# Regrouping the weight blocks and the product order of a two-tile transformer trunk

### Which function is being tuned?

```
for i in range(DEPTH):                       # 2 layers, x is (4, 4096, 1024)
    h = rmsnorm(x, pre_mix_g[i])
    proj = h @ w_in[i] + b_in[i]             # 5120 wide: z, u, v, gate a, gate b
    z = proj[..., :1024]
    u, v = split(gelu(proj[..., 1024:3072]))
    ga, gb = split(sigmoid(proj[..., 3072:]))
    # pooling: trailing means over 2, 4, 8, 16 tokens (one window per 256 channels) minus z,
    # a 256x256 map per group, a scale per channel
    ya = pool_mixer(z, pool_w[i], pool_scale[i]) @ w_pa[i]
    # v normed over its channels, mixed within chunks of 128 tokens by a triangular matrix per head
    yb = (u * (W_s @ layernorm(v) + b_s)) @ w_pb[i]
    x = x + rmsnorm((ga * ya + gb * yb) @ w_o[i], post_mix_g[i])
    f = square(relu(rmsnorm(x, pre_ffn_g[i]) @ w_ff1[i])) @ w_ff2[i]
    x = x + rmsnorm(f, post_ffn_g[i])
    x = x + rmsnorm(sigmoid(x @ w_ple_gate[i]) * (p[i] @ w_ple_proj[i]), post_ple_g[i])
```

### What does the change do?

The blocks are taken two or three at a time: u, u and the first half of z; v, v and the first half of gate a; the second half of z, gate a's second half and gate b's first; gate b's second half, the pooled map and a's first half; and so on through ff1 and ff2 in turns of 3, 3, 2 and 2, 3, 3. The gating product of the mixing matrix moves from gate a to gate b. The statistics of v are turned into scale and shift for both tiles in one instruction of each kind. The first tile is loaded in four parts, and its norm comes before that of the halo. The load and masking of the mixing matrix go to another unit behind tile A's last stage, and its product with ones into the next layer. The scheduler holds a switch of ScalarE's function table back for 400 ns of its modelled time.

```diff
+HOLD_NS = 400.0
...
-                    t = max(free[k], min(o.ready for o in ps))
+                    def may(o):
+                        if o.table is None or o.table == table:
+                            return o.ready
+                        return max(o.ready, table_end + HOLD_NS)
+                    t = max(free[k], min(may(o) for o in ps))
...
+                        if may(o) > t:
                             continue
...
+        def load_first():
+            for d in range(4):
+                P.dma("sp", "f%d" % d, lambda e, d=d: e.dma_start(
+                    out=SA.X[:, 2 * d:2 * d + 2, :], in_=xT[:, 2 * d:2 * d + 2, HALO - 16:HALO + TT]), 2000.0,
+                    writes=SA.rX[2 * d:2 * d + 2])
+            P.dma("sp", "xh", lambda e: e.dma_start(out=XH, in_=xT[:, :, 0:HALO]), 2000.0, writes=rXH)
+            w_issue(SA.rX[4:6])
+            load_x(SB, 1)
+            for _ in range(NWBUF - 1):
+                w_issue(rXH)
...
+            rw[0] = (wsf, rwsf)
...
+
+        def sgu_setup2(l):
+            wsf, rwsf = rw[0]
...
+            def z_half(self, b, half):
+                S = self.S
+
+                def evac(fi, bks):
+                    slot = S.zn % S.zslots
+                    S.zn += 1
+                    w = COLS - S.zoff
+                    b0 = slot * w * 4
+                    self.pool_chunk(half * 4 + fi, S.flat(6, b0, w), S.rr(6, b0, b0 + w * 4), bks)
+                yield from self.fm(b, self.h, self.rh, 8, evac, cbl=self.zcbs)
+                w_done(S)
...
+            def in_half(self, b, unit, func, table, bcol, half, after=None):
                 S, l = self.S, self.l
-                a, b = self.r
-                for half in range(2):
-                    def evac(fi, bks, half=half):
-                        fc = half * 4 + fi
-                        col = l * 32 + bcol + fc
-                        P.op("act", act_ns(self.n, True, 1), lambda e: e.activation(
-                            out=sv(S.u(unit, fc, a, b), self.cbs), in_=ps(bks, self.cbs), func=func,
-                            bias=BIN[:, col:col + 1]), reads=[rPS[bk] for bk in bks] + [rC], writes=[S.rU[unit][fc]],
-                            table=table)
-                    af = None if after is None else (lambda fi, half=half: after(half * 4 + fi))
-                    yield from self.fm(bs[half], self.h, self.rh, 8, evac, after=af)
-                    w_done(S)
+                x0, x1 = self.r
+
+                def evac(fi, bks):
+                    fc = half * 4 + fi
+                    col = l * 32 + bcol + fc
+                    P.op("act", act_ns(self.n, True, 1), lambda e: e.activation(
+                        out=sv(S.u(unit, fc, x0, x1), self.cbs), in_=ps(bks, self.cbs), func=func,
+                        bias=BIN[:, col:col + 1]), reads=[rPS[bk] for bk in bks] + [rC], writes=[S.rU[unit][fc]],
+                        table=table)
+                yield from self.fm(b, self.h, self.rh, 8, evac, kouter=(unit == 3 and half == 0), after=after)
+                w_done(S)
+
+            def u_half(self, b, half):
+                return self.in_half(b, 3, AF.Gelu_apprx_tanh, "gelu", 8, half)
+
+            def ga_half(self, b, half):
+                return self.in_half(b, 4, AF.Sigmoid, "sigmoid", 16, half)
+
+            def gb_half(self, b, half):
+                return self.in_half(b, 5, AF.Sigmoid, "sigmoid", 24, half,
+                                    after=lambda fi: self.sgu_head(half * 4 + fi))
 
...
+            def o_half(self, blk, half):
+                S = self.S
+                yield from self.fm(blk, lambda k, c0, c1: S.u(5, k, c0, c1), lambda k: [S.rU[5][k]], 8,
+                                   lambda fi, bks: self.evac_O((2, 3), half * 4 + fi, bks, V_POSTMIX),
+                                   kouter=(half == 0))
+                w_done(S)
...
-        load_x(SA, 0)
-        P.dma("sp", "xh", lambda e: e.dma_start(out=XH, in_=xT[:, :, 0:HALO]), 3000.0, writes=rXH)
-        w_issue()
-        load_x(SB, 1)
-        for _ in range(NWBUF - 1):
-            w_issue(SA.rX)
-        sgu_setup_at = (SB, 5, 0)
+        def v_norm():
+            P.op("act", 300.0, lambda e: e.activation(
+                out=RSTD[:], in_=MVA[:, :, :, 1], func=AF.Ln, bias=EPSC[:, 0:1], scale=1.0),
+                reads=SA.rMV + SB.rMV + [rOne], writes=[rRSTD], table="ln")
+            P.op("act", 210.0, lambda e: e.activation(out=RSTD[:], in_=RSTD[:], func=AF.Exp, scale=-0.5),
+                 reads=[rRSTD], writes=[rRSTD], table="ln")
+            P.op("dve", 100.0, lambda e: e.scalar_tensor_tensor(
+                out=NMR[:], in0=MVA[:, :, :, 0], scalar=-1.0, in1=RSTD[:], op0=ALU.mult, op1=ALU.mult),
+                reads=SA.rMV + SB.rMV + [rRSTD], writes=[rNMR])
+
+
+        P.op("dve", 60.0, lambda e: e.memset(MVA[:], 1.0), writes=SA.rMV + SB.rMV)
+        load_first()
         first = Pass(SA, 0, 0)
-        first.halo_norm()
         first.premix_squares()
         first.premix_norm()
+        first.halo_norm()
         bias_setup()
+        sgu_setup(0, SA, 2, 0)
         prev = None
         for st in range(NTILE // 2):
             for l in range(L):
                 A, B = Pass(SA, st, l), Pass(SB, st, l)
                 nxt = (st, 1) if l == 0 else ((st + 1, 0) if st + 1 < NTILE // 2 else None)
-                bs = w_take(2)
-                ins = []
+
+                def both(n, gens, ia=(), ib=()):
+                    bs = w_take(n)
+                    run(gens(A, bs), ia)
+                    run(gens(B, bs), ib)
+
+                ia = []
                 if prev is not None:
-                    ins.append((0, prev.post_ple))
-                ins.append((0 if prev is None else 6, B.premix_squares))
-                ins.append((2 if prev is None else 7, B.premix_norm))
-                if prev is None:
-                    ins.append((5, lambda: sgu_setup(0, *sgu_setup_at)))
-                run(A.z_stage(bs), ins)
+                    ia.append((0, prev.post_ple))
+                ia += [(4 if prev is None else 0, B.premix_squares), (6 if prev is None else 9, B.premix_norm),
+                       (10, lambda: sgu_setup2(l))]
+                both(3, lambda T, w: [T.u_half(w[0], 0), T.u_half(w[1], 1), T.z_half(w[2], 0)], ia)
                 if prev is not None and prev.last:
                     load_x(SB, B.t)
-                run(B.z_stage(bs))
-                bs = w_take(2)
-                run(A.v_stage(bs))
-                run(B.v_stage(bs))
-                A.v_norm()
-                B.v_norm()
-                bs = w_take(2)
-                run(A.in_stage(bs, 3, AF.Gelu_apprx_tanh, "gelu", 8))
+                bs = w_take(3)
+                run([A.v_stage(bs), A.ga_half(bs[2], 0)])
+                run([B.v_stage(bs)])
+                v_norm()
+                A.v_normed()
+                B.v_normed()
+                run([B.ga_half(bs[2], 0)])
                 if st == 0 and l == 0:
                     A.sgu_halo()
-                run(B.in_stage(bs, 3, AF.Gelu_apprx_tanh, "gelu", 8))
-                bs = w_take(2)
-                run(A.in_stage(bs, 4, AF.Sigmoid, "sigmoid", 16, after=A.sgu_head))
-                run(B.in_stage(bs, 4, AF.Sigmoid, "sigmoid", 16, after=B.sgu_head))
-                bs = w_take(2)
-                run(A.in_stage(bs, 5, AF.Sigmoid, "sigmoid", 24))
-                run(B.in_stage(bs, 5, AF.Sigmoid, "sigmoid", 24))
-                bs = w_take(3)
-                run(A.pa_stage(bs))
-                run(B.pa_stage(bs))
-                bs = w_take(2)
-                run(A.pb_stage(bs))
-                run(B.pb_stage(bs))
-                bs = w_take(2)
-                run(A.o_stage(bs))
-                run(B.o_stage(bs), [(0, A.post_mix)])
-                for j in range(0, 8, 2):
-                    bs = w_take(2)
-                    ia, ib = [], []
-                    if j == 0:
-                        ia = [(0, B.post_mix), (3, A.ffn_eps)]
-                        ib = [(0, A.ffn_eps2)]
-                        A.load_p()
-                        B.load_p()
-                    elif j == 2:
-                        ia = [(0, B.ffn_eps), (5, B.ffn_eps2)]
-                    run(A.ff1_stage(bs, j), ia)
-                    run(B.ff1_stage(bs, j), ib)
-                for j in range(0, 8, 2):
-                    bs = w_take(2)
-                    run(A.ff2_stage(bs, j))
-                    run(B.ff2_stage(bs, j), [(0, A.post_ffn)] if j == 6 else [])
-                if nxt is not None:
-                    sgu_setup(nxt[1], SA, 0, 4 * SA.cb[0])
+                both(3, lambda T, w: [T.z_half(w[0], 1), T.ga_half(w[1], 1), T.gb_half(w[2], 0)])
+                both(3, lambda T, w: [T.gb_half(w[0], 1), T.pm_stage(w[1]), T.pa_half(w[2], 0)])
+                both(2, lambda T, w: [T.pa_half(w[0], 1), T.pb_half(w[1], 0)])
```

(192 more changed lines are left out.)

### What did one profiled run look like?

One profiled execution on the slowest core, in us unless ns is written; L12 is line 12 of the kernel. 1 busy time (PEld: TensorE's weight loads), 2 busy tenths in 40 slices (PEclk: granted clock), 3 DMA queues, 4 the chain that ended last, 5 costly groups with the idle time before them and its releaser, 6 DMA issues.

```text
span 2420.5 us, 30282 instructions; the slowest of 8 cores (2391.9 to 2420.5 us)
## 1 busy us (share of the span) xinstructions
PE 2161.5 (89%) x10636; PEld 1065.5 (44%) x10818; DVE 1027.0 (42%) x1610; ACT 878.3 (36%) x1363; POOL 82.2 (3%) x156
## 2 busy tenths in 40 slices
PE   3889998999687999999877899999966799999995
PEld 1346665666442444444322344444422344444442
DVE  3633354402475335530358245542046733553026
ACT  2253244312444424421253640732135362253124
POOL 0000000000000000000000000000000000000000
PEclk8778998999898999999988999999988899999998
DMA  7123443554142454444545335444423143444421
GB/s 170 35 35 62 80 77 46 73 81 67 33 73 34 77 82 78 67 80 70 107 131 136 52 64 85 68 79 77 75 52 53 35 79 70 79 69 82 82 55 70
DMA packets 36279, 176.84 MB, mean 73 GB/s; under 512 B 3234, under 2 KB 6434, under 8 KB 18722
## 3 DMA queue, kind: packets, MB, share of 16 engines
q0 software_dynamic: 22912, 148.92, 37.1%
q1 hardware_dynamic: 13220, 25.98, 3.4%
HBM read 315.40 MB, written 8.39 MB: 134 GB/s over the span
## 4 chain that ended last, share of the span: by engine, by line
PE 79%; DVE 6%; issue 6%; ACT 6%; DMA 3%; DVEq 0%; SPq 0%; ACTq 0%
PE PS L554 68%; PE PS L676 6%; PE PS L471 2%; DMA XB<-xT 2%; PE PS L782 1%; DVE S L634 1%; PE PS L680 1%; DMA U0A<-wsT 1%; ACT U0A L879 1%; DVE XA L874 1%; PE PS L764 1%; DVE XB L869 1%; DVE XA L869 1%; PE PS L991 1%; DMA BF<-bsbc 1%
## 5 line engine op out<-in xcount | busy, mean ns | idle before, releaser
L554 PE MATMUL PS<-U0A,WB 128*128 128x512 bf16 (+2 forms) x2915 | 539.2, 345 | 41.4 <-DVE U2A L906 17.2
L554 PE MATMUL PS<-U0B,WB 128*128 128x512 bf16 x2239 | 516.8, 386 | 27.6 <-DVE U0B L524 12.3
L554 PEld LDWEIGHTS PS<-U0A,WB 128*128 128x128 bf16 x2944 | 294.5, 101 | 268.4 <-issue 53.2
L554 PEld LDWEIGHTS PS<-U0B,WB 128*128 128x128 bf16 x2304 | 226.6, 99 | 297.9 <-issue 60.9
L904 ACT ACTIVATE TMP<-PS 128x512 f32<-128x512 f32 (+1 forms) x256 | 150.8, 598 | 272.2 <-PE PS L554 267.0
L831 ACT ACTIVATE U1A<-PS 128x512 bf16<-128x512 f32 (+1 forms) x64 | 38.4, 600 | 387.4 <-PE PS L554 387.4
L383 POOL DMA_DIRECT2D WB<-wst x144 | 76.3, 531 | 2262.6 <-PE PS L554 1627.4
L554 PE MATMUL PS<-U2A,WB 128*128 128x512 bf16 (+1 forms) x627 | 129.4, 356 | 19.1 <-ACT TMP L981 10.8
L554 PE MATMUL PS<-U2B,WB 128*128 128x512 bf16 x499 | 124.6, 395 | 15.7 <-ACT TMP L981 15.0
L676 PE MATMUL PS<-WB,U0A 128*128 128x512 bf16 x251 | 80.9, 479 | 47.9 <-ACT U56B L619 47.4
L554 PE MATMUL PS<-U3A,WB 128*128 128x512 bf16 (+1 forms) x634 | 117.2, 337 | 0.3
(11 more groups left out here) (191 smaller groups left out, 2293.0 us busy)
## 6 DMA issues: line engine op xcount, KB each, us to landing
WB<-wst POOLq DMA_DIRECT2D x136, 1024.0 KB, 10.2
XB<-xT SPq DMA_DIRECT2D x2, 2048.0 KB, 26.8
WB<-wst POOLq DMA_DIRECT2D x8, 512.0 KB, 6.3
outT<-XA SPq DMA_DIRECT2D x16, 256.0 KB, 2.3
outT<-XB SPq DMA_DIRECT2D x16, 256.0 KB, 3.9
XA<-xT SPq DMA_DIRECT2D x1, 2112.0 KB, 18.2
BF<-bsbc SPq DMA_DIRECT2D x4, 512.0 KB, 14.8
U56A<-xT SPq DMA_DIRECT2D x2, 1024.0 KB, 20.8
```

The costliest lines, as they stand in the source:

```text
L554: return lambda e: e.matmul(PS[:, bk, 0:w], WB[:, b, k * kstride + fi * 128: k * kstride + (fi + 1) * 128], rhs(k, c0, c0 + w), start=(k = ...
```

### How fast was the old version?

| what | before |
|---|---|
| median of 3 runs | 2402.05 us (2400.47 to 2585.93) |
| profiled execution | 2422.13 us |
| span of its slowest core | 2420.5 us (the cores: 2391.9 to 2420.5) |
| TensorE busy | 2161.5 us, 89% |
| VectorE busy | 1027.0 us, 42% |
| ScalarE busy | 878.3 us, 36% |
| TensorE's share of the chain that ended last | 79% |

### What happened to the run time?

Faster: a run takes 4.1% less time than it did.

The changed kernel took 2302.69 us (median, 2302.23 to 2303.43), the kernel before 2403.12 us; the ratio is 0.9586, with a 95% interval of 0.9567 to 0.9605. Times here are medians of all runs of a kernel and ratios are of its fast runs, because a few runs were slow, with four of the eight cores at a lower granted clock (2518.57 us with turns of two, for example); without them no median here moves by more than 1.7 us. The page of the changed kernel, its slowest core: the span, the busy times, the granted clock in 40 slices, and the shares of the chain that ended last.

The account below looks back on a forecast made before the run. TensorE was taken to bound the kernel, with the gain in its waits and the slower matmuls after them. The terms summed as 2402 - 46 - 26 - 9 - 10 - 34 + 20 = 2297 us; predicted 2295 us, range 2235 to 2355.

Parts of the forecast that it names:

- v's wait: v products wait 51.3 us in 14 waits because VectorE's pooling falls behind; splitting the pooled chunks returns 46 us.
- The mixing matrix: Its product waits 31.0 us for a late load and mask; earlier load and later product return 26 us.
- More slack for norms and residuals: Three blocks per turn give these chains half as much slack again: about 10 us from 17.2 us of waits.
- New waits: 20 us set against the gain: VectorE pools beside the gating, ScalarE changes its function table once more per layer.
- The start: The 25.0 us wait for the halo's norm becomes a wait for the first quarter loads: 9 us back.
- The last stage's sigmoid: TensorE's waits for this sigmoid, 25.9 us, were left as they are.
- Slower matmuls after a wait: Eight matmuls take 3.57 us after a wait, 1.90 us later; some 20 fewer waits return about 34 us.
- Starved weights, the strongest way to the other side: One block loaded ahead, 10.2 us to land; 52 turns each waiting 4 us would add 208 us, giving 2505 us.
- The rival: Set up for the experiments: the gain comes from ScalarE's order, with fewer function table switches; no chance given.

### Why was the prediction nearly right?

The forecast was 2295 us, the kernel took 2302.7 us against 2403.1 us before. **The main cause of the 100 us is that TensorE waits less for VectorE and for chains that VectorE and ScalarE run.** Putting three parts of the change back, one on the other, took the kernel from 2302.7 us to 2323.2 us (turns of two blocks instead of three behind the norms), to 2356.0 us (also the mixing matrix's load, mask and product back between ff2 and the last stage) and to 2411.2 us (also both halves of the pooled input, z, in one turn right ahead of v). That is 20.5, 32.8 and 55.1 us, and more than the whole gain.

Where it shows in the trace: on core 1, with the same matmuls in both kernels, TensorE's idle time fell by 76.2 us and its busy time by 21.2 us.

- **v's wait: right.** It was forecast that pooling on VectorE, 16 chunks in one run for two tiles, held v back, and that 46 of 51 us would return. The wait of 50.7 us went to none. With both pooled halves in one turn again, on top of the other two parts put back, it was back at 48.0 us and the kernel 55.1 us slower, the largest part. In the kernel with the longer turns it was not enough merely to place the second half ahead of v: with v's products of one tile between the heavy chunks of the two tiles, v waited for nothing and the kernel lost only 5.9 us. This points to how much TensorE work the 16 chunks are spread over; no other placement was tried.
- **The mixing matrix: right amount, wrong reason.** 26 us were forecast from its new place, out of a wait of 31.0 us on the core of the page, and on core 1 its wait of 24.2 us did go. But with its place alone undone the kernel took 2305.5 us and waited 1.0 us for it. Its load follows tile A's residual, and with a turn of three ff2 blocks that residual was done 7.2 us before ff2 ended, with a turn of two 0.2 us before. Only with turns of two as well did 22.9 us of waits return, and 32.8 us of time. Two parts of the change hid the same wait, so undoing one says little of it.
- **More slack for norms and residuals: mechanism right, size too small.** 10 us were forecast. Tile B's first norm (22.4 us), its last stage's input (7.0 us) and w_o's evacuation (4.9 us) vanished from the waits, and 7.7 us went from ff1 and tile A's first norm: 42 us. With turns of two blocks alone 31.7 us of such waits came back, and the kernel took 2323.2 us. The product w_o of tile B took 14.1 us of it back, since half of its input is now made right before it, in the same turn.
- **New waits: too small.** 20 us were forecast. The gating product waits 10.7 us, gate a's evacuation 18.0 us, w_o 14.1 us, and smaller ones bring the new waits to about 47 us without the start. The gating product waits for a bank with a pooled chunk, which is the forecast's reason; its picture of ScalarE was wrong: it has 49 table loads instead of 61, not one more per layer. It is held up by the joined v statistics: all eight normalisations stand between tile B's v and the sigmoids that free the banks. Timeline of ScalarE in the changed kernel, core 1, second layer:

```profile
726.92 1.28 ACT L1080 ACT_TABLE_LOAD   x1 [1.25 <-DVE MVA L715]
...
729.26 1.24 ACT L728 ACTIVATE U2A<-U56A,NMR,RSTD 128x1024 bf16<-128x1024 f32 x1 [0.44 <-DVE NMR L1085]
...
737.19 1.23 ACT L728 ACTIVATE U2B<-U56B,NMR,RSTD 128x1024 bf16<-128x1024 f32 x1
738.44 1.28 ACT L740 ACT_TABLE_LOAD   x1
739.73 2.42 ACT L740 ACTIVATE U4B<-PS,CPACK 128x512 bf16<-128x512 f32 x4
```

From 726.9 to 739.7 us ScalarE empties no bank, and a wait of TensorE of 6.8 us for these sigmoids ends at 740.6 us. That separate statistics would avoid it was not tried.

- **The start: wrong.** 9 us were forecast from the four part loads. The first product with weights began at 28.3 us instead of 33.4 us on core 1, but TensorE was busy 53.8 us of the first 100 us against 53.2 us before. Tile B's input landed no sooner (its squares began at 48.9 us, before at 46.0 us), and the scheduler had put its squares ahead of the evacuation of tile A's first products:

```profile
48.86 4.27 ACT L542 ACTIVATE U1B<-XB 128x512 bf16<-128x512 f32 x8 [28.88 <-DMA XB<-xT]
53.15 1.28 ACT L740 ACT_TABLE_LOAD   x1
54.45 1.29 ACT L740 ACTIVATE U3A<-PS,CPACK 128x528 bf16<-128x528 f32 x2
```

TensorE waited 21.2 us for that evacuation. The single load was not put back by itself, so this rests on the trace alone.

- **The last stage's sigmoid: nearly as forecast.** The forecast left its waits as they were; the two of them went from 45.0 to 37.0 us on core 1.
- **Slower matmuls after a wait: right in kind, smaller.** 34 us were forecast at 1.67 us per wait saved, 21.2 us came. The new waits brought slow matmuls of their own. The two levels show in the timeline of the kernel with all three parts put back: 64 matmuls of 512 columns in 13.98 us where nothing waits, or 218 ns each, and eight in 3.55 us just after a wait, or 444 ns, which are the levels of 2.4 and 1.2 GHz. The Trainium skill (TensorE: Matmul & The Clock Gate, "Wait — 56ns, not 53.3ns?") gives 215.7 and 426.7 ns from start to start for 512 columns at these levels; the trace agrees within 5%, and its durations run to the end of the last matmul.
- **Starved weights, the strongest way to the other side: did not happen.** It was feared that each of the 52 turns waits for a block, as three of four buffers are held. On six cores of the changed kernel no wait ends with a weight block; on cores 0 and 7 one does, of 9.3 and 9.4 us, ahead of the first product with weights. A block took 8.7 us from issue to landing against 10.2 us before.

So the sum came out right with offsetting terms, and its closeness is in part luck: about 71 us of waits were forecast net (91 away, 20 new), 76 us were measured (133 away, 57 new, 9 of them at the start, each wait set against the one that answers to it), and the slow matmuls gave 13 us less than forecast.

The rival, that ScalarE's order of table switches did it, fell: without the scheduler's hold there were 59 table loads instead of 49 and the time was 2301.8 us. The Trainium skill (ScalarE: Activation LUTs, "What ACT_TABLE_LOAD costs") puts a load at about 1283 ns and a switch with its drain at about 2.66 us. The trace agrees with the first. For the second it shows 1.3 us: the load above starts at 738.44 us, 0.02 us after the end of the normalisation before it, and the sigmoid at 739.73 us.

### What carries over to other kernels?

Where two tiles take turns, ask whether an off-path engine's burst fits into the TensorE work between its first product and the next user of its slots and banks. Here undoing the split of the burst cost 55.1 us, with the other two parts undone too; of the two places tried for its second part, one took 5.9 us more than the other. Two parts of a change can hide the same wait: undo them together before calling either of them useless. And list the banks' readers for each new order: here ScalarE stood 28.9 us before one late input at the start, and the banks behind it in its order stayed full.

### What was not expected?

Undone one at a time, the mixing matrix's new place cost 2.8 us, the pooled order 5.9 us and the longer turns 20.5 us, 29 us of a gain of 100 us; undoing turns, place and pooled order together cost 108.5 us. The 5.9 us undid the pooled order only in part. The surprise was the mixing matrix: 2.8 us alone, 32.8 us once the turns were short.
